# Six weight blocks of the first own tile cast straight into the ring and stored from there

**Profiler page.** One profiled execution on the slowest core, in us unless ns is written; L12 is line 12 of the kernel. 1 busy time (PEld: TensorE's weight loads), 2 busy tenths in 40 slices (PEclk: granted clock), 3 DMA queues, 4 the chain that ended last, 5 costly groups with the idle time before them and its releaser, 6 DMA issues.

```text
span 1085.4 us, 16740 instructions; the slowest of 8 cores (1078.7 to 1085.4 us)
## 1 busy us (share of the span) xinstructions
PE 1014.8 (93%) x5308; PEld 480.5 (44%) x5308; DVE 515.9 (48%) x775; ACT 499.5 (46%) x807; POOL 466.2 (43%) x479
## 2 busy tenths in 40 slices
PE   4898897879999999999999999999999999999997
PEld 1343333334444445444444454444444444474456
DVE  2879997664655414236554143355651432440013
ACT  3888983484545534234455342344554333233211
POOL 1243245346439844215288532062686430426400
PEclk9999999899999999999999999999999999999999
DMA  8899989555969994476467845763777466569632
GB/s 180 240 232 187 196 146 129 105 185 117 193 141 159 164 220 116 175 261 175 101 143 146 181 112 174 249 193 111 154 148 165 117 173 214 118 116 160 164 105 78
DMA packets 25924, 174.78 MB, mean 161 GB/s; under 512 B 2896, under 2 KB 5072, under 8 KB 6992
## 3 DMA queue, kind: packets, MB, share of 16 engines
q0 software_dynamic: 8976, 73.93, 42.2%
q1 hardware_dynamic: 16000, 93.50, 26.2%
q10 hardware_dynamic: 864, 6.29, 1.4%
HBM read 229.28 MB, written 27.26 MB: 236 GB/s over the span
## 4 chain that ended last, share of the span: by engine, by line
PE 73%; DVE 7%; issue 6%; DMA 5%; ACT 5%; POOL 3%; DVEq 0%; ACTq 0%; POOLq 0%; SPq 0%
PE psF L903 19%; PE psF L890 16%; PE psP L726 11%; PE psP L748 8%; PE psF L849 3%; DMA sb_wring<-scr 3%; PE psF L726 3%; PE psX L841 3%; PE psY L841 2%; DVE sb_R L1506 2%; DMA sb_wring<-wblk 2%; ACT L957 1%; PE psS L716 1%; PE psP L882 1%; PE psF L882 1%
## 5 line engine op out<-in xcount | busy, mean ns | idle before, releaser
L890 PE MATMUL psF<-sb_h,sb_wring 128*128 128x512 bf16 x976 | 221.1, 379 | 2.5 <-ACT sb_rl L1226 2.2
L903 PE MATMUL psF<-sb_hid,sb_wring 128*128 128x512 bf16 x928 | 209.6, 379 | 0.0
L1965 POOL TENSOR_TENSOR sb_hid<-sb_rl 128x512 bf16<-128x512 f32 x128 | 137.5, 1078 | 128.3 <-ACT sb_rl L1226 125.5
L726 PE MATMUL psP<-sb_h,sb_wring 128*128 128x512 bf16 x608 | 151.7, 389 | 13.2 <-DVE sb_h L1456 8.9
L748 PE MATMUL psP<-sb_wring,sb_h 128*128 128x512 bf16 x592 | 143.2, 386 | 11.8 <-DMA sb_wring<-scr 7.0
L890 PEld LDWEIGHTS psF<-sb_h,sb_wring 128*128 128x128 bf16 x976 | 95.0, 98 | 118.9 <-issue 5.3
L1226 ACT ACTIVATE sb_rl<-psF 128x512 f32<-128x512 f32 x124 | 73.6, 596 | 140.8 <-PE psF L890 107.9
L903 PEld LDWEIGHTS psF<-sb_hid,sb_wring 128*128 128x128 bf16 x928 | 88.3, 98 | 98.6
L726 PEld LDWEIGHTS psP<-sb_h,sb_wring 128*128 128x128 bf16 x608 | 59.7, 99 | 93.9 <-issue 30.1
L1620 DVE TENSOR_TENSOR sb_x<-psF,sb_x 128x512 f32<-128x512 f32 x53 | 36.5, 689 | 133.2 <-PE psF L903 119.9
L748 PEld LDWEIGHTS psP<-sb_wring,sb_h 128*128 128x128 bf16 x592 | 57.6, 99 | 83.2 <-issue 18.8
(11 more groups left out here) (225 smaller groups left out, 1468.4 us busy)
## 6 DMA issues: line engine op xcount, KB each, us to landing
sb_wring<-scr SPq DMA_DIRECT2D x67, 1024.0 KB, 7.1
sb_wring<-wblk POOLq DMA_DIRECT2D x52, 1024.0 KB, 11.6
scr<-wblk POOLq DMA_DIRECT2D x13, 1024.0 KB, 18.0
sb_x<-xt SPq DMA_DIRECT2D x10, 1024.0 KB, 18.1
outT<-sb_x ACTq DMA_DIRECT2D x6, 1024.0 KB, 6.7
scr<-sb_wring SPq DMA_DIRECT2D x5, 1024.0 KB, 31.1
sb_x<-xt POOLq DMA_DIRECT2D x2, 1280.0 KB, 9.0
sb_x<-xt SPq DMA_DIRECT2D x4, 512.0 KB, 8.2
```

The costliest lines, as they stand in the source:

```text
L726: ins = pe.matmul(out, lhsT=w3[:, c, cols], rhs=h1(st)[:, c, :], start=(c == 0), stop=(c == 7))
L890: ins = pe.matmul(out, lhsT=w3[:, c, (u % 4) * 128:(u % 4 + 1) * 128], rhs=H[1][:, c, :], start=(c == 0), stop=(c == 7))
L903: ins = pe.matmul(out, lhsT=w3[:, f, :], rhs=hid[:, f, :], start=(f == 0), stop=(f == 31))
L1965: p.tensor_tensor(out=hid[:, u, :], in0=rl[u % 2], in1=rl[u % 2], op=ALU.mult).then_inc(sems["p_hid"], 1)
```

**Old kernel.**

| what | value |
| --- | --- |
| median time | 1086.81 us |
| the profiled execution: time, span of its slowest core | 1086.92 us, 1085.4 us |
| PE, DVE, ACT, POOL busy | 1014.8, 515.9, 499.5, 466.2 us |
| 80 to 160 us: PE busy, DVE busy, DMA share | 69.41, 74.19 us, 1.01 |
| 160 to 240 us: PE busy, DVE busy, DMA share | 62.71, 55.41 us, 0.66 |
| 240 to 320 us: PE busy, DVE busy, DMA share | 76.60, 45.13 us, 0.72 |
| 320 to 400 us: PE busy, DVE busy, DMA share | 78.56, 32.58 us, 1.00 |

**Task.**

```python
h = rmsnorm(x, norm1_g)
xa, ga, q, k, v, gr, sa, sb = split(h @ w_in)      # widths 512 x6, 1024, 1024
ya = gelu(ga) * rg_lru(causal_conv4(xa))
yb = silu(gr) * head_rmsnorm(retention(rope(q), rope(k), v))
m  = sigmoid(sa) * (ya @ w_branch_a) + sigmoid(sb) * (yb @ w_branch_b)
x  = x + m @ w_out
x  = x + relu(rmsnorm(x) @ w_ff1)**2 @ w_ff2
out = rmsnorm(x)
```

**Patch.** Blocks 5 to 10 are no longer cast to scratch in DRAM. At their first use, in tile 4, GpSimd casts each straight into its slot of the ring, and SyncE then copies the slot to scratch; later tiles load them from scratch as before. The remaining casts to scratch (7 in place of 13) are spread anew: none, 1, 1, 1 in the four prefix tiles (before none, 2, 3, 3), three in tile 4's first part (before one), the last in its merge. SyncE's rotary load of tile 4 moves ahead.

```diff
--- before.py
+++ after.py
@@ -28,7 +28,8 @@
 HT = T // 2
 SPLIT_U = 6
 SOFT = tuple(range(14, 22)) + (22, 24, 26, 28)
-PREFIX_CASTS = (0, 2, 3, 3)
+SOFT_FIRST = (5, 6, 7, 8, 9, 10)
+PREFIX_CASTS = (0, 1, 1, 1)
 
 FIRST = (0, 3, 4, 2, 1)
 
@@ -552,11 +553,14 @@
 
     w_order = []
     w_end = {}
+    w_first = {}
+    w_keeps = []
     for pos, (kind, st, i) in enumerate(walk):
         if kind in BLK:
             key = block_of(kind, st, i)
             if key not in w_end:
                 w_order.append(key)
+                w_first[key] = pos
             w_end[key] = (pos, finished(kind, st, i))
 
 
@@ -568,14 +572,19 @@
     for key in w_order:
         if key not in w_place:
             s = min(range(5), key=lambda s: w_end[in_slot[s]][0])
-            name = ("l_s%d" if key[1] in SOFT else "l_w%d") % s
+            once = key[0] == NST and key[1] in SOFT_FIRST
+            soft = key[1] in SOFT or once
+            name = ("l_s%d" if soft else "l_w%d") % s
             w_uses[name] += 1
-            (w_soft if key[1] in SOFT else w_loads).append((key[1], s, in_slot[s], w_end[in_slot[s]]))
+            before = in_slot[s] if in_slot[s][0] == NST and in_slot[s][1] in FIRST + SOFT_FIRST else None
+            (w_soft if soft else w_loads).append((key[1], s, before, w_end[in_slot[s]]))
             w_place[key] = (s, name, 16 * w_uses[name])
+            if once:
+                w_keeps.append((key[1], s, 16 * w_uses[name], w_first[key]))
             in_slot[s] = key
     walk_pos = {step: pos for pos, step in enumerate(walk)}
 
-    CAST_REST = [5, 6, 7, 8, 9, 10, 11, 12, 13, 23, 25, 27, 29]
+    CAST_REST = [11, 12, 13, 23, 25, 27, 29]
 
     def conv_done(n):
 
@@ -646,26 +655,35 @@
             load_rotary(2)
             load_x(3)
 
-            def keep(s):
-                q.wait_ge(f"l_s{s}", 16)
-                if s == 0:
+            def keep(b, s, val):
+                q.wait_ge(f"l_s{s}", val)
+                if val == 16 and s == 0:
                     q.wait_ge("l_half", 16)
-                sync.dma_start(out=scr[FIRST[s]], in_=wring[:, s, :]).then_inc(sems[f"l_c{FIRST[s]}"], 16)
-
-            for s in range(3):
-                keep(s)
+                sync.dma_start(out=scr[b], in_=wring[:, s, :]).then_inc(sems[f"l_c{b}"], 16)
+
             sync.dma_start(out=cb, in_=cb_d).then_inc(sems["l_cb"], 16)
             load_x(4)
             load_rotary(3)
-            keep(3)
-            keep(4)
+            for s in range(3):
+                keep(FIRST[s], s, 16)
+            load_rotary(4)
+            keep(FIRST[3], 3, 16)
+            keep(FIRST[4], 4, 16)
+            keeps = list(w_keeps)
+
+            def keep_upto(pos):
+
+                while keeps and keeps[0][3] <= pos:
+                    b, s, val, _pos = keeps.pop(0)
+                    keep(b, s, val)
+
             load_x(5)
-            load_rotary(4)
             for i, (b, s, before, (_pos, freed)) in enumerate(w_loads):
-                if i == 2:
+                keep_upto(_pos)
+                if i == 0:
                     load_rotary(5)
                 q.wait_ge(freed[0], freed[1])
-                if before[0] == NST and before[1] in FIRST:
+                if before:
                     q.wait_ge(f"l_c{before[1]}", 16)
                 q.wait_ge(f"l_c{b}", 16)
                 sync.dma_start(out=wring[:, s, :], in_=scr[b]).then_inc(sems[f"l_w{s}"], 16)
@@ -1991,26 +2009,34 @@
                 rope("q", st, 0)
                 conv_bf16(st, 2)
                 conv_bf16(st, 3)
+                load_blocks(walk_pos["xa", st, 3])
                 decayed_k(st, 0)
                 state_decay(st, 0)
                 rope("k", st, 1)
                 rope("q", st, 1)
+                cast(1)
                 rope("k", st, 2)
                 rope("q", st, 2)
                 cast(1)
                 decayed_k(st, 1)
                 rope("k", st, 3)
+                load_blocks(walk_pos["k", st, 3])
                 state_decay(st, 1)
                 rope("q", st, 3)
+                load_blocks(walk_pos["q", st, 3])
                 decayed_k(st, 2)
                 ret_gate(st, 0)
+                load_blocks(walk_pos["v", st, 3])
                 state_decay(st, 2)
                 decayed_k(st, 3)
                 ret_gate(st, 1)
+                cast(1)
                 state_decay(st, 3)
+                load_blocks(walk_pos["gr", st, 3])
                 ret_gate(st, 2)
                 gated_in(st, 0)
                 gated_in(st, 1)
+                load_blocks(walk_pos["ga", st, 3])
                 ret_gate(st, 3)
                 gated_in(st, 2)
                 gated_in(st, 3)
```

**Estimate beforehand.** PE was taken to bound the kernel nearly throughout. About 3 us won at gr, perhaps 1 us from PE's clock, nothing in the prefix and little lost in tile 4 summed to minus 3 us: 1083.8 us, range 1079.5 to 1089.0.

**Effect.** New time over old: 1.0069, so slower.

The changed kernel takes 1094.44 us against 1086.84 us before (medians of four): the ratio is 1.0069, with a 95% interval of 1.0049 to 1.0089. It is slower by 7.6 us. One execution of 1161.49 us, in which a die ran at a lower clock, is left out of the ratio. The profiled execution took 1093.8 us; its slowest core, 2, spans 1092.3 us.

What follows compares the result with a forecast made beforehand.

Steps and rivals of the forecast that it cites:

- PE bounds the kernel: Whole kernel: PE is the limit nearly throughout, and idle time in tile 4 is never caught up, so savings there reach the end.
- win 1 to 4 us: PE's wait before gr's first product: gr lands between 187.5 and 190.5 us, not at 191.4, winning about 3 us.
- 9 had been estimated: gr's cast load in tile 4: 11.6 us in the median among other traffic, estimated at 9 alone.
- 1 us had been allowed for this: gr's eight products in tile 4: perhaps 1 us more won where PE's clock recovers.
- the prefix gains nothing from less DMA work: Prefix tiles: less DMA work, but no gain, because DVE paces them.
- the branches' block would just be in time: Tile 4: the block leaves GpSimd at 230.4 us, is needed at 250.51; two transfers, 17 to 20 us in a mixed queue, fit.
- run beside: Tile 4: copies to scratch run beside the branches' block and the cast just ahead of it; no separate size given.
- the other side: Tile 4: cast, branches' block and copies interfere, block 8 us late, about 1091 us; slower by over 0.2% has chance 0.19.

**Why the prediction was wrong.**

The main cause of the 7.6 us: with the change, tile 4 asks of the DMA engines about all that they can do, and the blocks of the ring land behind PE. (The ring is the five slots in SBUF from which PE takes its weights.) Six blocks that were plain loads from scratch (3.1 us of all engines each, by the page after) became casting loads (6.5 us each) with a store of their own behind them (3.1 us), and two more casts to scratch stand in the tile's first part than before. From the issue of gr's load at 174.6 us to the landing of the branches' block at 250.4 us there were nine casting transfers issued, 9 x 6.5 = 58 us, and three stores, a load and a quarter block by SyncE, 4.25 x 3.1 = 13 us: 71 of 76 us, and the trace shows the engines busy 98% of the time from 175 to 250 us, where they had been busy 59%. The branches' block took 27.8 us to land and PE waited 8.9 us for it, which used up the lead of some 8 us that it had. What makes the kernel slower than before comes behind: waits of 2.4 and 2.9 us at the second sb block and at the next tile's xa, and products that ran slower behind the three waits (5.3 us more than at the full clock, against 1.7 in the kernel before). That the sum is the cause is shown by taking parts away, one at a time: without casts to scratch in tile 4 the same load landed in 8.9 us and the kernel took 1085.8 us, without the stores it took 1085.7 us, and with only three of the six blocks loaded directly and the casts left in place 1084.8 us, each within 0.1% of the kernel before. Issuing the branches' block earlier didn't help: 1096.6 us, and a wait stood at the next block in place of that one.

Point by point:

- That PE bounds the kernel and what it loses in tile 4 reaches the end was right. From the first w_ff1 product to the end the slowest core takes 781.2 us before and 781.3 after.
- That gr, the first block that tile 4 must wait for, would land soon after its issue and win 1 to 4 us was right in kind, and too small. GpSimd reached the load at 174.6 us, 4 us sooner than taken over from the trace before, since it no longer stood 15.9 us for the next x tile behind full queues. The load took 9.4 us, where 9 had been estimated. The wait fell from 7.03 to 2.99 us, PE came to it 3.4 us sooner, and gr's eight products took 1.89 us instead of 3.57, where 1 us had been allowed for this. The lead was 7.4 us at gr's first product, not 3.
- That the prefix gains nothing from less DMA work was right up to 160 us (PE busy 69.4 and 69.6 us of 80), and wrong for what follows directly, the 3.4 us just named.
- That the branches' block would just be in time is the step that failed. The prediction counted one cast and this block, 12.4 us of the engines, and made 17 to 20 us of them for the copies beside, a step for which it had no row. It set them from 230.4 us on, as if the queue were empty then, and against PE's need at 250.5 us, without moving that need forward by its own lead. The load left at 222.6 us and took 27.8. The loads issued at 196.5, 202.2 and 205.0 us landed in 16.9, 20.6 and 25.9 us, the last at 230.9, eight microseconds behind the issue of the branches' block at 222.6. And since gr had come sooner, PE wanted the block at 241.8 us and not at 250.5. The arithmetic for one pair of transfers was made, the one for the whole stretch (nine, not two) was not, although the cost per megabyte stood in the same paragraph. That the block landed at 250.4 us, just where 230.4 + 20 would have put it, is chance: it had left 8 us sooner and took 8 us longer.
- The stores were given no term of their own, only copies that "run beside". By the traces they cost in two ways: they take the engines' time (without them the branches' block landed in 21.2 us), and SyncE holds each later load of a slot until the store of that slot is done, one of which took 30.9 us. The chain that ended last runs through that store to the wait at xa, which the prediction didn't have. No run separates the two.
- The prediction named the other side: the block 8 us late, 1091 us. The size came close by luck. The block was 8.9 us late because PE came that much sooner, and that only took the lead back; the rest of the way to 1094.4 us is the two waits and the slower products behind, which it didn't have.

The Trainium skill, "DMA: Bandwidth & Descriptors", section "Issuing engines are not separate DMA queues", says that transfers issued by ScalarE, SyncE and GpSimd all end up on the same 16 DMA engines and interleave there. By that statement the stores could not run for free beside GpSimd's casts; the traces agree, 27.8 us to landing with them and 21.2 without.

Where did the lead go in the kernels without the late waits? Most of it is not there. In the profiled executions the median core's first w_ff1 starts 3.1 to 4.3 us before that of the kernel before, without the casts, without the stores, or with three direct blocks. But the profiled execution of the kernel before was not taken beside these kernels: its middle core took 1083.1 us, and in the runs beside them it takes 1080.0 on average. There the middle core takes 1080.2 us without the casts in tile 4, 1079.3 without the stores and 1077.7 with three direct blocks. Only the last has a lead of any size, 2.3 us, and its slowest core ends only 0.5 us sooner (1083.1 against 1083.6). In its profiled execution the cores are already 9.1 us apart at the scores of tile 4 (184.1 to 193.2 us; 7.0 in the kernel before), and from there to w_ff1 they need 107.7 to 112.1 us, the most on the core whose granted clock from 200 to 250 us was lowest (0.88; the others 0.91 to 0.97). That this scatter eats the lead fits the numbers; it was not tested, and what spreads the cores is not known.

**What to carry to other kernels.**

Moving transfers out of a stretch where the DMA engines are full can be worth little if compute there is paced by something else (here 0.19 us of PE's work up to 160 us, and 3.4 us right behind), and it costs dearly where they land in a stretch with a deadline per block. Before such a move add up, for the whole stretch and not for the neighbours of one transfer, each queue's megabytes times their cost by the page, and compare with the time until PE wants the last of them: here 71 us of engine work, all issued before PE wanted the branches' block, against the 67 us from 174.6 to 241.8. And move the deadline forward by the lead that the change is to win. A time to landing that grows from one issue to the next was the sign that the sum had been passed. Then another order didn't help; less work did.

**What the runs showed of the hardware.**

- A casting transfer (float32 in DRAM to bf16) takes 6.2 us of all 16 DMA engines per landed megabyte, a plain one 2.9 us. One that was issued into idle engines (share 0.00 from 160 to 174 us) landed in 9.4 us, one beside little else (share 0.62 from 228 to 238 us, without casts in tile 4) in 8.9; in the full queue they took up to 29.6.
- The two remedies don't add up. Taking the casts to scratch out of tile 4 gave 1.0007 of the time before, leaving out the stores from the ring 1.0001, both together 0.9974, though each alone took some 7 us off the changed kernel (1.0069). The last ratio is from another chip than the first two.
- TensorE's products were slow behind its waits. After 8.9 us of standing, the clock granted from 250 to 260 us was 0.78, and four products took 1.87 us, the next four 1.91 and later ones 1.03. With an earlier issue of the branches' block, the clock granted to one core from 270 to 290 us was 0.86 although PE was busy throughout.
- An operation of VectorE that takes 0.75 us elsewhere (a scalar_tensor_tensor of the convolution, on 128x512 float32) took 6.03 us in the kernel before, from 157.96 to 163.99 us, while GpSimd ran four tensor_tensor operations from 158.51 to 163.44; in the changed kernel, where GpSimd's four had begun 4 us sooner and ran until 160.28, it took 1.75 us from 157.39. Without the casts in tile 4 one core showed 7.88 us for the same line, beginning 0.2 us after GpSimd's, and another, whose GpSimd came later, 0.75 four times. So on these cores the arrival of an x tile, on which GpSimd waits, moved VectorE's chain by some 4 us. The Trainium skill, "Advanced Engine Details and Errata", section "VectorE Performance Modes", says that GpSimd shares VectorE's second SBUF port, so that its instructions and VectorE's in a two-port mode block each other. The overlap fits that, but no run here shows whether this operation runs in such a mode, or separates the port from other causes.
